# The entry to the experts: order of the squares, a gather on four column groups, and where the first down tiles are loaded

**Trace summary.** One profiled execution on the slowest core, in us unless ns is written; L12 is line 12 of the kernel. 1 busy time (PEld: TensorE's weight loads), 2 busy tenths in 40 slices (PEclk: granted clock), 3 DMA queues, 4 the chain that ended last, 5 costly groups with the idle time before them and its releaser, 6 DMA issues.

```text
span 1076.9 us, 11360 instructions
## 1 busy us (share of the span) xinstructions
PE 916.0 (85%) x4458; PEld 471.7 (44%) x4458; DVE 334.7 (31%) x601; ACT 204.0 (19%) x435; POOL 52.9 (5%) x128
## 2 busy tenths in 40 slices
PE   4999999999999888767777766766678999999997
PEld 2666564674544522222222212222223785644773
DVE  2299615473472331111111101001114365412022
ACT  2123322221452210000000000000004114411121
POOL 0200000000200100000000000000001000000000
PEclk9899999999999989998888888888988999999999
DMA  9973633642699799999999999999999397004200
GB/s 348 344 261 125 227 118 117 234 157 78 234 337 395 276 392 428 423 427 428 428 428 428 428 428 428 428 428 428 428 428 399 141 331 294 1 24 152 79 1 39
DMA packets 66343, 310.20 MB, mean 288 GB/s; under 512 B 2833, under 2 KB 5060, under 8 KB 53636
## 3 DMA queue, kind: packets, MB, share of 16 engines
q1 hardware_dynamic: 63844, 301.04, 70.0%
q0 software_dynamic: 2464, 8.68, 2.4%
HBM read 308.66 MB, written 1.05 MB: 288 GB/s over the span
## 4 chain that ended last, share of the span: by engine, by line
PE 60%; DMA 31%; DVE 3%; ACT 2%; issue 2%; SPq 1%; POOL 0%; POOLq 0%; DVEq 0%; ACTq 0%
PE bank L867 36%; DMA ring<-w_up_dram 27%; PE bank L1262 8%; PE bank L886 3%; PE bank L1551 3%; DMA ring<-w_in_dram 2%; DMA ring<-w_down_dram 2%; PE bank L1458 1%; PE bank L1014 1%; PE bank L1284 1%; PE bank L897 1%; PE bank L876 1%; PE bank L1464 1%; ACT junk L1564 1%; PE bank L1488 1%
## 5 line engine op out<-in xcount | busy, mean ns | idle before, releaser
L1262 PE MATMUL bank<-ring,ilat 128*32 128x512 f32 x972 | 147.4, 757 | 103.3 <-DMA ring<-w_up_dram 102.3
L1262 PEld LDWEIGHTS bank<-ring,ilat 128*32 128x32 f32 x972 | 40.6, 134 | 205.2 <-issue 204.0
L2437 DVE TENSOR_TENSOR state<-state,bank 64x512 f32<-64x512 f32 x16 | 11.0, 690 | 303.1 <-ACT state L1811 303.1
L867 PE MATMUL bank<-ring,hT 128*128 128x512 f32 x224 | 97.1, 593 | 0.0
L867 PE MATMUL bank<-hT,ring 128*128 128x256 f32 (+1 forms) x320 | 88.0, 436 | 4.0 <-DVE hT L2009 2.0
L867 PE MATMUL bank<-ring,kT 128*128 128x512 f32 (+1 forms) x192 | 81.9, 584 | 0.8 <-DVE kT L2549 0.8
L867 PEld LDWEIGHTS bank<-hT,ring 128*128 128x128 f32 x320 | 62.5, 197 | 28.7 <-issue 21.5
L1284 PE MATMUL bank<-ring,ilat 128*32 128x512 f32 x512 | 58.5, 595 | 13.8 <-ACT ilat L1815 12.5
L867 PEld LDWEIGHTS bank<-ring,hT 128*128 128x128 f32 x224 | 42.4, 190 | 52.6 <-issue 51.7
L1296 PE MATMUL bank<-state,ilat 128*128 128x512 f32 x128 | 59.2, 605 | 0.0
L1811 ACT ACTIVATE state<-bank 64x512 f32<-64x512 f32 x16 | 9.5, 592 | 254.5 <-PE bank L1262 254.5
(11 more groups left out here) (368 smaller groups left out, 1051.0 us busy)
## 6 DMA issues: line engine op xcount, KB each, us to landing
ring<-w_down_dram SPq DMA_DIRECT2D x32, 2048.0 KB, 23.7
ring<-w_up_dram SPq DMA_DIRECT2D x29, 2048.0 KB, 23.3
ring<-w_gate_dram SPq DMA_DIRECT2D x29, 2048.0 KB, 18.8
ring<-w_ada_dram SPq DMA_DIRECT2D x24, 2048.0 KB, 9.1
ring<-w_in_dram SPq DMA_DIRECT2D x8, 2048.0 KB, 13.2
ring<-fno_w_in_dram SPq DMA_DIRECT2D x4, 2048.0 KB, 13.0
ring<-w_out_dram SPq DMA_DIRECT2D x2, 2048.0 KB, 9.0
ring<-mla_w_in_dram SPq DMA_DIRECT2D x2, 2048.0 KB, 19.5
```

The lines of the kernel that those rows point to most:

```text
L867: ins = pe.matmul(o, l, r, start=start and i == 0, stop=stop and i == len(terms) - 1)
L1262: ins = pe.matmul(bank[0][32 * t:32 * t + 32, :], xin_cur[:, j, :], x[:, n0:n0 + TN], start=j == 0, stop=j == J - 1)
L2437: dve.tensor_tensor(hm, eg, bank[0][64:P, :], ALU.mult).then_inc(freed[0], 1)
```

**Old kernel.**

| what | value |
|---|---|
| median of 3 runs | 1079.23 us (1076.66 to 1079.52) |
| the profiled execution | 1078.76 us, span 1076.9 us |
| mean granted TensorE clock | 0.946 |
| TensorE busy with products | 916.0 us, 85% of the span |
| VectorE, ScalarE, GpSimd busy | 334.7, 204.0, 52.9 us |
| moved by DMA | 310.20 MB, mean 288 GB/s |
| chain that ended last | PE 60%, DMA 31%, DVE 3%, ACT 2%, issue 2% |

**Reference program.**

```python
x_lat = x_lat + gt1 * rmsnorm(y_lat, norm_post_mix[l])
h_lat = modulate(rmsnorm(x_lat, norm_pre_ffn[l]), sh2, sc2)
f_lat = expert_choice_ffn(h_lat, w_router[l], w_gate[l], w_up[l], w_down[l])
x_lat = x_lat + gt2 * rmsnorm(f_lat, norm_post_ffn[l])

def expert_choice_ffn(h, w_router, w_gate, w_up, w_down):
    b_, t_, d_ = h.shape
    cap = CAPACITY_FACTOR * t_ // N_EXPERTS            # 32
    aff = jax.nn.softmax(jnp.einsum("btd,de->bte", h, w_router).astype(jnp.float32), axis=-1)
    top_aff, top_idx = lax.top_k(jnp.swapaxes(aff, 1, 2), cap)
    xin = jax.vmap(lambda hb, ib: hb[ib])(h, top_idx)
    g = jnp.einsum("becd,edf->becf", xin, w_gate)
    u = jnp.einsum("becd,edf->becf", xin, w_up)
    y = jnp.einsum("becf,efd->becd", jax.nn.silu(g) * u, w_down) * top_aff[..., None].astype(h.dtype)
    return jax.vmap(lambda yb, ib: jnp.zeros((t_, d_), h.dtype).at[ib.reshape(-1)].add(yb.reshape(-1, d_)))(y, top_idx)
```

**Change tried.** The gather uses four column groups of TensorE instead of two: each group computes 256 of the 1024 columns (instead of 512) into its own 32 partitions of the bank. The rows therefore lie as 128 x 256 instead of 64 x 512, the copy and the scale and shift are laid out for that, and two transposes of 128 x 128 replace four of 64 x 128. In ScalarE's program the copy of a block's transposed rows stands behind the squares of the next branch instead of ahead of them. Half of each of expert 0's two down tiles (the second half of slot 4's, the first half of slot 5's, 1 MB each) is issued behind the first two extra tiles of expert 1, and only the other halves remain where the whole tiles were issued.

```diff
--- before.py
+++ after.py
@@ -605,7 +605,7 @@
         hmT = ilat[:, 256:512].rearrange("p (j n) -> p j n", j=4)
         s_cur = ilat[:, 512:768]
         hidden_rows = state[:, 512:1024]
-        token_rows = modr1[0:64, :]
+        token_rows = modr1[:, 0:T]
         eg, hm = state[0:64, 0:512], hidden_rows[0:64]
         yb = [state1[:, i * 512:(i + 1) * 512] for i in range(2)]
 
@@ -694,7 +694,14 @@
                 if s < EARLY_SLOTS:
                     wait_filled(sp, last_reader(occupants[s][-1]))
                 w, half = expert_tiles[s]
-                sp.dma_start(expert_slot(s), expert_src(w, 0, half)).then_inc(landed[s], 16)
+                j0, j1 = {EARLY_SLOTS: (0, 2), EARLY_SLOTS + 1: (2, JH)}.get(s, (0, JH))
+                sp.dma_start(expert_slot(s)[:, j0 * D:j1 * D], expert_src(w, 0, half)[:, j0 * D:j1 * D])\
+                  .then_inc(landed[s], 16)
+
+            def first_half(s, j0):
+                w, half = expert_tiles[s]
+                sp.dma_start(expert_slot(s)[:, j0 * D:(j0 + 2) * D], expert_src(w, 0, half)[:, j0 * D:(j0 + 2) * D])\
+                  .then_inc(sem("first_halves"), 16)
 
             def extra_tile(k):
                 s, j0, j1, dst = extra[k]
@@ -719,6 +726,9 @@
             wait_filled(sp, ("o", TB - 1))
             extra_tile(0)
             extra_tile(1)
+            sp.wait_ge(sem("scratch_done"), 1)
+            first_half(EARLY_SLOTS, 2)
+            first_half(EARLY_SLOTS + 1, 0)
             for _, s in first_slots[2:]:
                 first_tile(s)
             wait_copied(sp, ("y", TB - 1, 1))
@@ -1223,15 +1233,16 @@
             fills(ins, ("posT",))
             def gather(x):
                 for b in range(TB):
-                    for g in range(2):
-                        ins = pe.matmul(bank[2][32 * g:32 * g + 32, :], x[:, b, :], xr3[:, b, g * TN:(g + 1) * TN],
+                    for q in range(4):
+                        half, pair_j = divmod(q, 2)
+                        ins = pe.matmul(bank[2][32 * q:32 * q + 32, 0:T], x[:, b, :],
+                                        spread(xr3[:, b, :])[:, half, 2 * pair_j:2 * pair_j + 2, :],
                                         start=b == 0, stop=b == TB - 1)
                 ins.then_inc(sem("gathered"), 1)
 
             def turn_tokens():
-                for jj in range(4):
-                    ins = pe.transpose(bank[1][:, jj * 64:jj * 64 + 64], spread(token_rows)[:, 0, jj, :],
-                                       ident[0:64, 0:64])
+                for jj in range(2):
+                    ins = pe.transpose(bank[1][:, jj * P:(jj + 1) * P], token_rows[:, jj * P:(jj + 1) * P], ident)
                 return ins
 
             def scatter_matrix():
@@ -1322,6 +1333,7 @@
             pe.wait_ge(sem("weighted0"), 1)
             scatter_matrix().then_inc(sem("turned"), 1)
             next_gather(0)
+            pe.wait_ge(sem("first_halves"), 32)
             down(0)
             next_operands(0)
             for b in range(TB):
@@ -1781,12 +1793,17 @@
                         act.wait_ge(sem("x_updated"), 2 * (TB * (k - 2) + b) + n + 1)
                     square(xr3[:, b, n * TN:(n + 1) * TN], 4 + 2 * b + n, D, n == 1)
 
-            for b in range(TB):
-                branch_norm("y", b)
-                residual_norm(0, b)
+            def take_turned(b):
                 o = wait_filled(act, ("x1T", b, 0))
                 frees(st, act.activation(h2T[:, 0:4, b * P:(b + 1) * P],
                                          o[:, :].rearrange("p (j t) -> p j t", j=4), ACT.Copy), ("x1T", b, 0))
+
+            for b in range(TB):
+                branch_norm("y", b)
+                if b:
+                    take_turned(0)
+                residual_norm(0, b)
+            take_turned(1)
 
             act.wait_ge(sem("logit_max"), 1)
             for b in range(TB):
@@ -2408,14 +2425,14 @@
 
             def rows_out(e):
                 dve.wait_ge(sem("gathered"), e + 1)
-                dve.tensor_copy(token_rows, bank[2][0:64, :]).then_inc(sem("rows_ready"), 1)
+                dve.tensor_copy(token_rows, bank[2][:, 0:T]).then_inc(sem("rows_ready"), 1)
 
             def tokens_out(e, turned):
                 dve.wait_ge(sem(turned), e + 1)
-                mod = [mc[:, FFN, k, :].rearrange("p (g j c) -> p g j c", g=2, c=1).broadcast_to([P, 2, 4, CAP])
+                mod = [mc[:, FFN, k, :].rearrange("p (g j c) -> p g j c", g=4, c=1).broadcast_to([P, 4, 2, CAP])
                        for k in range(2)]
-                x = xin_cur.rearrange("p (g j) c -> p g j c", g=2)
-                dve.tensor_tensor(x, bank[1][:, 0:T].rearrange("p (j g c) -> p g j c", j=4, g=2), mod[1], ALU.mult)\
+                x = xin_cur.rearrange("p (g j) c -> p g j c", g=4)
+                dve.tensor_tensor(x, bank[1][:, 0:T].rearrange("p (j g c) -> p g j c", j=2, g=4), mod[1], ALU.mult)\
                    .then_inc(sem("xin_scaled"), 1)
                 dve.wait_ge(sem("xin_scaled"), e + 1)
                 dve.tensor_tensor(x, x, mod[0], ALU.add).then_inc(sem("xin_ready"), 1)
```

**Effect.** Run time stayed within half a per cent, down by 0.36%.

The changed kernel takes 1074.82 us (median of 19 runs, 1071.80 to 1077.05) against 1078.71 us for the kernel before (19 runs, 1076.00 to 1081.23): 3.9 us less, a ratio of 0.9964 with a 95% interval of 0.9955 to 0.9972. It is faster, and the time lies 0.1 us from the predicted one.

The account below looks back on a forecast made before the run. The weight stream was taken to bound the kernel from about 400 us; 1.1 + 2.7 + 0.3 + 0.2 = 4.3 us on the entry chain, within the stream's 4.9 us, start it earlier: 1074.9 us, between 1072.3 and 1077.9 us.

Parts of the forecast that it names:

- the gain is set at the entry and not inside the loop: Sixteen experts' loop: weight stream bounds it from about 400 us, so a shorter gather for each expert cannot show.
- the halves fill the hole and take 4.9 us out of the queue: DMA queue at 348 to 354 us: 2.1 MB go into idle time, taking 4.9 us out ahead of third expert's rows.
- the strongest way to a slower kernel: Entry: halves delay the second pair of gate and up tiles, first expert waits 2 us more, 1081.5 us; slower 0.04.
- The squares, forecast at 1.1 us: Entry chain: second block's squares moved ahead of a copy that waits for transposes; at most 1.2 us gained, taken as 1.1.
- The gather, forecast at 2.7 us: First expert's gather at the entry: four column groups cut 3.63 us to 0.9 us, a gain of 2.7 us.
- The copy and the transposes, forecast at 0.3 and 0.2 us: Entry chain: copy falls from 0.69 to about 0.42 us; two transposes for four save 0.2 us more.
- The forecast of 4.3 us: Entry chain: summed gain of squares, gather, copy and transposes, just within the 4.9 us the stream can give back.
- the stream's start, set by two moments: Entry: stream becomes continuous by how much is left to load and when the first expert frees its rows; 4.3 us earlier.

**Why the prediction was right, and where two of its steps missed.**

**The main cause of the 3.9 us.** The weight stream bounds the experts, and it now becomes continuous about 4 us earlier, because two things moved together: 2.1 MB of the first down tiles went into a hole of the DMA queue (share 0.24 to 1.00 between 348 and 354 us), and the first expert freed the rows of its weight tiles, into which the third expert's first loads go, 4.0 us earlier (382.96 us, from 386.97). Between 348 and 400 us the DMA engines moved 361 GB/s instead of 323, 2.0 MB more, worth 4.6 us at the 429 GB/s of the loop. With the early halves alone the kernel took 1078.65 us, ratio 0.9993 (0.9979 to 1.0007), and the DMA engines idled for 4 us ahead of the rows instead. With the shorter chain alone (squares and gather, without the halves) it took 1076.90 us, ratio 0.9979 (0.9965 to 0.9993), 2.0 us less than before. Both together give 3.9 us. That the halves need the shorter chain is shown by the idle time in the trace; that the two together give more than their sum (1.6 us by the medians, 0.9 us by the ratios) is not, since the intervals hold 0.

**The forecast that the gain is set at the entry and not inside the loop: it agrees with the traces.** It had argued that the loop waits for its weights in every expert. From a tile's issue to the product that waits for it, it is as long after as before (23.04 us, from 23.54), and the loop's gather did not even become shorter: 2.00 us where it was 1.90 us at full clock. No run changed the loop alone.

**The forecast that the halves fill the hole and take 4.9 us out of the queue: right.** The DMA share was 0.08 from 382 to 384 us, with the first row load issued at 382.96 us; before, it had been 0.98 from 382 to 387 us. The weight tile behind the halves was issued at the same time (353.79 us), so the strongest way to a slower kernel, late tiles for the first expert, did not happen: its products never waited for weights.

**The squares, forecast at 1.1 us: too small, 1.75 us.** ScalarE's squares of the second block of the mixer's output stood behind a copy that waits for transposes. The step took the gain to be the wait from the mixer's last product to their start, at most 1.2 us, and left out the work that waited with them. That block has two squares, one for each half of the output, and VectorE multiplies each half behind its square. Before, the squares began at 361.69 and 362.41 us and the two products ran from 362.48 us for 1.41 us. In the changed kernel the first square runs at 353.85 us, as soon as its half of the output is there, and its product at 354.64 us; left are one square at 360.72 us and one product at 361.51 us, for 0.69 us. So the chain lost 0.97 us of wait and 0.72 us of VectorE's first product, and the last square moved from 362.41 to 360.72 us, by the same 1.69 us. At the gather's start it was 1.75 us. More was hardly to be had: from 349.89 to 367.07 us the changed kernel's chain lies on TensorE alone.

**The gather, forecast at 2.7 us: too large, 1.6 us, and for another reason.** This is the step that failed. It priced the new gather at 0.9 us from the rate of the gate and up products, which read their operand in order, and it counted 8 instructions for the gather where there are 16 (the columns are halved, but the calls doubled). It also took the old gather's 3.63 us for a matter of its two column groups. The old gather ran at a mean granted clock of 0.53, most of it at the lower level (1.2 GHz); at 2.4 GHz, in the loop, it takes 1.90 us. The new one takes 2.0 us at either level (a granted clock of 0.50 in one kernel, of 1.00 in another). So on four groups the gather is no faster; it only ceased to depend on the clock, and the 1.6 us are about what the half clock had cost in the one profile before. With the old gather put back alone into the changed kernel (with its copy and transposes) the clock was low again, at 0.60 over the gather, which took 3.07 us, and the kernel 1076.62 us, ratio 0.9978 (0.9964 to 0.9993), 1.8 us more than the changed one. What bounds it is the read of its moving operand: read in order of its columns instead of 4 elements apart, one product of 256 columns took 379 ns instead of 631 ns, the whole gather 1.11 us, and the kernel 1072.31 us, ratio 0.9949 (0.9932 to 0.9965). That kernel computes another result, since its rows have their columns in another order; and as its loop gathers in order too, its time does not price the entry alone.

The Trainium skill says in SBUF — State Buffer, section "Door 1: The DMA port swizzle", that SBUF is read in lines of 16 bytes and that each access which crosses to a new line pays a penalty. At a step of 4 float32 elements every column lies on a line of its own, and the trace agrees: 631 ns against 379 ns. The same note gives four float32 elements as how far one can stride for free; a step of exactly four was not free here, and the measurement decides.

**The copy and the transposes, forecast at 0.3 and 0.2 us: right** (0.69 to 0.44 us, and 0.70 to 0.45 us: 0.25 us each).

So the chain moved by 1.75 + 1.59 + 0.25 + 0.25 = 3.84 us to the first product (385.69 to 381.84 us), and by 4.0 us to the rows. The forecast of 4.3 us was near because one term was 1.1 us too large and another 0.65 us too small; that the two errors partly cancel is luck, and so is the 0.1 us between the forecast and the measured time. What held was the structure of the argument (the stream's start, set by two moments), and not each of its terms.

**What stays open.** How much of a delay of the chain is paid in time. In the one profile of each kernel the stream pays it in full. In the 46.2 us from the issue of the weight tile behind the halves (353.79 us) the changed kernel moved 353 GB/s; with the gather done twice, the squares put back and the gather put back it was 334, 333 and 327 GB/s, and with the halves alone 317. At 429 GB/s these are 2.0, 2.2, 2.8 and 3.9 us of the stream, for rows freed 1.8, 2.0, 2.5 and 4.0 us later. In time the first three lost 0.8, 1.25 and 1.8 us by the medians, 1.3 us on average, and 0.9 us on average by the ratios. That is less than one for one, but the runs of one kernel scatter by 1.4 us (standard deviation of the changed kernel's 19), so that no single one of the three tells the full price from a smaller one.

Also open is the place of the half clock: it lay over the gather in the profile before and in that of the kernel with the gather put back, and nowhere between 378 and 400 us in the changed one or in the one with the gather done twice. With one profile of each kernel it is not shown whether the schedule or the moment of the run decides it, and so the gather's 1.6 us hold for this pair of profiles. Nor is it shown where the 2.5 us of the gather read in order come from: in its one profile the rows were freed no earlier than in the changed kernel (29.4 us after the issue of that weight tile, against 29.2), with the first expert's products at 9.41 us where the granted clock was 0.50 up to 384 us.

**What to carry to other kernels.**

When a stream of loads has a hole and a later wait for a buffer to be freed, filling the hole alone moves the idle time to that wait; find both moments, when the queue runs empty and when the buffer is free, and shorten what gets to the later one. Before pricing a product by another's rate, compare their access patterns and the granted clock of the stretch that each was read from: a strided moving operand can cost more than the column groups save. And where instructions stand in an engine's program behind a wait that they do not need, count all of them, and what waits for them on other engines.

**What the hardware showed that was not expected.**

- A float32 product of 256 columns whose moving operand steps by 16 bytes took 631 ns, longer than one of 512 columns read in order (592 ns), and 379 ns with 256 columns in order.
- Bound by that read, the gather's time was the same at a granted clock of 0.50 and of 1.00 (2.0 us), while the one read in order on two column groups went from 1.90 us at 1.00 to 3.07 us at 0.60 and 3.61 us at 0.53.
- TensorE's clock fell to half around the entry in six of eight profiles, between 377.6 and 379.7 us. How long TensorE was busy before it does not sort them: in the kernel before it had been busy for 4.03 of the 6 us from 372 us, and the clock fell at 379.6 us; in the changed kernel and in the one without the halves it had been busy for 3.00 of the same 6 us, and the clock stayed at full in the first and fell at 378 us in the second.
